# A two-layer trunk with hierarchical experts: the router reads the residual sum, and the expert groups and their loads take another order

**Trace summary.** One profiled execution on the slowest core, in us unless ns is written; L12 is line 12 of the kernel. 1 busy time (PEld: TensorE's weight loads), 2 busy tenths in 40 slices (PEclk: granted clock), 3 DMA queues, 4 the chain that ended last, 5 costly groups with the idle time before them and its releaser, 6 DMA issues.

```text
span 1044.2 us, 13222 instructions
## 1 busy us (share of the span) xinstructions
PE 873.0 (84%) x5572; PEld 583.7 (56%) x5572; DVE 304.0 (29%) x674; ACT 177.0 (17%) x387; POOL 26.5 (3%) x50
## 2 busy tenths in 40 slices
PE   4999999998986985679859998999998699567883
PEld 1787757876862442244338886587886345224321
DVE  2111323222557120101161233232346712110105
ACT  2101323210122110001021033142002211100001
POOL 0200000000000000000010000000000000000000
PEclk9899999999979998879979999999999889878997
DMA  9946963586648999999998315676555799999992
GB/s 378 409 181 276 384 242 125 205 286 249 280 189 327 432 426 430 430 412 396 426 422 348 148 34 198 274 293 242 161 242 192 292 430 429 428 428 428 427 426 106
DMA packets 38518, 324.48 MB, mean 311 GB/s; under 512 B 4920, under 2 KB 5048, under 8 KB 9392
## 3 DMA queue, kind: packets, MB, share of 16 engines
q1 hardware_dynamic: 34816, 313.02, 73.0%
q0 software_dynamic: 3200, 9.09, 2.7%
q10 hardware_dynamic: 432, 1.40, 0.3%
HBM read 321.06 MB, written 2.42 MB: 310 GB/s over the span
## 4 chain that ended last, share of the span: by engine, by line
PE 67%; DMA 21%; DVE 6%; issue 3%; ACT 3%; SPq 1%; DVEq 0%; ACTq 0%
DMA expert_gate_up<-in_w_gu 18%; PE ps L853 13%; PE ps L735 10%; PE ps L761 7%; PE ps L1014 6%; PE ps L928 5%; PE ps L1000 5%; PE ps L664 3%; PE ps L685 3%; DMA dense<-in_w_ada 2%; PE ps L875 2%; PE ps L965 2%; PE ps L823 2%; PE ps L705 2%; PE ps L886 2%
## 5 line engine op out<-in xcount | busy, mean ns | idle before, releaser
L853 PE MATMUL ps<-expert_gate_up,gathered_even 128*32 128x512 f32 x640 | 98.2, 679 | 57.6 <-DMA expert_gate_up<-in_w_gu 55.6
L735 PE MATMUL ps<-hT,dense 128*128 128x256 f32 x512 | 115.9, 385 | 0.0
L735 PEld LDWEIGHTS ps<-hT,dense 128*128 128x128 f32 x512 | 97.4, 193 | 16.1 <-issue 2.8
L853 PEld LDWEIGHTS ps<-expert_gate_up,gathered_even 128*32 128x32 f32 x640 | 28.9, 123 | 125.0 <-issue 125.0
L853 PE MATMUL ps<-expert_gate_up,gathered_odd 128*32 128x512 f32 x512 | 81.0, 592 | 7.1 <-DMA expert_gate_up<-in_w_gu 5.2
L761 PE MATMUL ps<-dense,hT 128*128 128x256 f32 (+1 forms) x320 | 69.4, 381 | 1.7 <-ACT hT L1130 1.7
L664 PE MATMUL ps<-dense,cond 128*32 128x256 f32 x768 | 55.3, 418 | 15.8 <-ACT cond L1223 11.8
L875 PE MATMUL ps<-expert_down,hiddenT 128*32 128x512 f32 x576 | 65.5, 594 | 2.3 <-ACT hiddenT L1194 2.3
L761 PEld LDWEIGHTS ps<-dense,hT 128*128 128x128 f32 x320 | 60.7, 201 | 10.4 <-ACT hT L1130 2.5
L1591 DVE TENSOR_TENSOR hidden<-hidden,ps 128x256 f32<-128x256 f32 x18 | 7.6, 421 | 200.8 <-ACT hidden L1190 200.8
L1014 PE MATMUL ps<-dense,zT 128*128 128x256 f32 x256 | 57.9, 388 | 4.2 <-DMA dense<-in_w_out 2.9
(11 more groups left out here) (239 smaller groups left out, 1029.2 us busy)
## 6 DMA issues: line engine op xcount, KB each, us to landing
expert_gate_up<-in_w_gu SPq DMA_DIRECT2D x64, 2048.0 KB, 18.2
expert_down<-in_w_dn SPq DMA_DIRECT2D x64, 1024.0 KB, 20.4
dense<-in_w_ada SPq DMA_DIRECT2D x48, 1024.0 KB, 9.1
dense<-in_w_in SPq DMA_DIRECT2D x28, 1024.0 KB, 11.8
dense<-in_w_o SPq DMA_DIRECT2D x8, 1024.0 KB, 6.1
dense<-in_w_out SPq DMA_DIRECT2D x8, 1024.0 KB, 4.8
dense<-in_w_c SPq DMA_DIRECT2D x4, 1024.0 KB, 28.4
dense<-in_w_uq SPq DMA_DIRECT2D x4, 576.0 KB, 6.0
```

Of the source, the lines that this page charges most:

```text
L735: last = mm(b[:, m * 256:(m + 1) * 256], w[:, k, m * P:(m + 1) * P], hT[:, k, :], start=(k == 0), stop=(k == KD - 1))
L853: last = mm(ps[32 * j:32 * j + 32, bank, :], xg[n % 2][:, k, at_ + j * CAP:at_ + (j + 1) * CAP], w_gu[BUFFER[held[j]]][:, k, :], start=(k ...
```

**Starting point.**

| what | value |
|---|---|
| median of 3 runs | 1045.0 us (1041.93 to 1045.13) |
| the profiled execution, and its span | 1046.35 us, 1044.2 us |
| PE busy | 873.0 us (84%) |
| DVE busy | 304.0 us (29%) |
| HBM read, and the mean rate | 321.06 MB, 310 GB/s |
| waits on gate and up loads in the chain that ended last | 18% of the span |
| slices 11 to 20 of 40 (about 261 to 522 us), GB/s | 280 189 327 432 426 430 430 412 396 426 |

**Reference program.**

```python
xp = layer_norm(DEEPNORM_ALPHA * xp + g1 * y, ln1_g[l], ln1_b[l])
y = hierarchical_moe(modulate(xp, sh2, sc2), *moe_w)
xp = layer_norm(DEEPNORM_ALPHA * xp + g2 * y, ln2_g[l], ln2_b[l])

def modulate(x, shift, scale):
    y = layer_norm_plain(x) * (1.0 + scale.astype(jnp.float32)) + shift.astype(jnp.float32)

def hierarchical_moe(h, rg_w, rg_b, re_w, re_b, w_gate, w_up, w_down):
    g_logits = (h @ rg_w + rg_b).astype(jnp.float32)
    e_logits = (h @ re_w + re_b).astype(jnp.float32)
    ... # best group of four, best two of its eight experts, their weights in combine
    hid = jax.nn.silu(jnp.einsum('bsd,edf->bsef', h, w_gate)) * jnp.einsum('bsd,edf->bsef', h, w_up)
    hid = hid * combine[..., None].astype(h.dtype)
    return jnp.einsum('bsef,efd->bsd', hid, w_down)
```

**Patch.** The router no longer reads the modulated second norm. Both norms and the modulation are linear in the residual sum once mean and deviation are known, so GpSimd folds scale, shift and the first norm's columns into a router matrix for each request, and TensorE multiplies the transposed residual sum by it between the output projection's matmuls; VectorE applies the deviations and offsets afterwards. The tokens are no longer transposed back: they are made row by row from the second norm with scale and shift rows, 1 MB of loads each for a layer.

Groups are now ten. Group 0 holds experts 0 and 1, each with 32 places for either request, gathered straight from the second norm; group 1 holds experts 2 to 5. Groups 2, 3 and 4 hold two experts of 64 places each, and these and the rest come by load, so the fixed experts are the six that fill the six buffers at first. The gate and up matmuls of group 1 stand ahead of the down matmuls of group 0. The loads of the six experts after the fixed ones are issued as six of gate and up, then six of down. The sort is done by small matmuls with a permutation.

```diff
@@ -32,22 +32,24 @@
 CAP = 32
 EPI = 4
 SLOTS = 6
-FIXED = 2 * EPI
+FIXED = SLOTS
 FREE = NE - FIXED
 CHUNK = 2 * EPI * CAP
 MAX_ROUNDS = 2 * P // CAP
-
-
-GROUPS = 9
+HEAVY = 6
+NEAR = 2
+OWN = NEAR * CAP
+HELD = 2 * NEAR + FIXED - NEAR + FREE
+
+
+GROUPS = 10
 SPLIT = 5
-FIRST_OF = (0, 4, 8, 10, 12, 16, 20, 24, 28)
-CHUNK_OF = (0, 0, 1, 1, 2, 2, 3, 3, 4)
-COLUMN_OF = (0, 128, 0, 128, 0, 128, 0, 128, 0)
-CHUNKS = 5
-GROUPS_OF = ((0, 1), (2, 3), (4, 5), (6, 7), (8,))
-PLACES_OF = ((0, 8), (8, 12), (12, 20), (20, 28), (28, 32))
-WIDE = 1
-PAIRS = (2, 3)
+TILES = ((0, 1, 0, 1), (2, 3, 4, 5), (6, 6, 7, 7), (8, 8, 9, 9), (10, 10, 11, 11), (12, 13, 14, 15),
+         (16, 17, 18, 19), (20, 21, 22, 23), (24, 25, 26, 27), (28, 29, 30, 31))
+BY_REQUEST = 1
+CHUNKS = 6
+PLACES_OF = (((0, 2, 32),), ((2, 6, 32),), ((6, 10, 64),), ((10, 12, 64), (12, 16, 32)), ((16, 24, 32),),
+             ((24, 32, 32),))
 ALPHA = float((2 * DEPTH) ** 0.25)
 LN_EPS, RMS_EPS = 1e-5, 1e-6
 NEG_INF = -1e30
...
 
-            def four_experts(l, a):
+            def next_experts(l, first, end):
 
                 with ExitStack() as hold:
-                    which = [whose(hold, e) for e in range(a, a + EPI)]
-                    for g in range(group_of(a), group_of(a + EPI - 1) + 1):
-                        for e in sorted(set(tiles(g))):
-                            main_load(l, e, which[e - a])
-                        for e in sorted(set(tiles(g))):
-                            main_down(l, e, which[e - a])
+                    which = [whose(hold, e) for e in range(first, end)]
+                    for e in range(first, end):
+                        main_load(l, e, which[e - first])
+                    for e in range(first, end):
+                        main_down(l, e, which[e - first])
 
...
@@ -530,31 +568,31 @@
                     if (kind, i) == ("ada", gap_ada(l)[0] + 3):
                         sp.wait_ge(z_ready, 8 * (l + 1))
                         gate_up_load(l, M[l], 5)
+                        down_load(l, M[l], 5)
+                        first_down(l, 3)
                         first_gate_up(l, 3)
-                        first_down(l, 3)
                     dense_load(l, kind, i)
                 first_gate_up(l, 4)
                 first_down(l, 4)
-                k, v = nth(l, ("tokens", 1))
-                sp.wait_ge(filled[k], v + 1)
-                down_load(l, M[l], 5)
-                for e in (6, 7):
-                    main_load(l, e)
-                for e in (6, 7):
-                    main_down(l, e)
                 sp.wait_ge(order_ready, l + 1)
-                for a in range(FIXED, FIRST_OF[SPLIT + 1], EPI):
-                    four_experts(l, a)
+                with ExitStack() as hold:
+                    which = [whose(hold, e) for e in range(6, 12)]
+                    for e in range(6, 12):
+                        main_load(l, e, which[e - 6])
+                    for e in range(6, 12):
+                        main_down(l, e, which[e - 6])
+                for g in range(5, SPLIT + 1):
+                    next_experts(l, TILES[g][0], TILES[g][-1] + 1)
                 sp.wait_ge(rounds_ready, l + 1)
                 r_more = sp.value_load(rounds[0:1, 0:1], min_val=0, max_val=MAX_ROUNDS - 1)
                 with sp.If(r_more > 0):
                     with sp.Fori(0, r_more) as r:
                         extra_loads(l, r)
                     sp.wait_ge(*reached(X[l], "done", 1))
-                for a in range(FIRST_OF[SPLIT + 1], NE, EPI):
-                    four_experts(l, a)
+                for g in range(SPLIT + 1, GROUPS):
...
+            def over_features(first, half, quarter, out):
+
+                TT = nc.gpsimd.tensor_tensor
+                src = wr[:, first:first + 2 * third].rearrange("p (a k e) -> p a k e", a=4, k=KD)
+                fold = wr[:, half:half + third].rearrange("p (a k e) -> p a k e", a=4, k=4)
+                link(TT(fold, src[:, :, 0:4, :], src[:, :, 4:8, :], ALU.add))
+                again = wr[:, quarter:quarter + third // 2].rearrange("p (a k e) -> p a k e", a=4, k=2)
+                link(TT(again, fold[:, :, 0:2, :], fold[:, :, 2:4, :], ALU.add))
+                TT(wr[:, out:out + 4 * RW].rearrange("p (a e) -> p a e", a=4), again[:, :, 0, :], again[:, :, 1, :],
+                   ALU.add).then_inc(sums_ready, 1)
+
+            def route_weights(l):
+
+                TT = nc.gpsimd.tensor_tensor
+                wide = lambda c: c.unsqueeze(3).to_broadcast(grid)
+                both = lambda c: c.unsqueeze(1).unsqueeze(3).to_broadcast(grid)
+                mean_ = means[:, :, :].unsqueeze(2).to_broadcast(grid)
+                b, n = nth(l, ("g", 7))
+                pool.wait_ge(drained[b], n + 1)
+                pool.wait_ge(cols_ready, 4 if l == 0 else 8)
+                pool.wait_ge(small_in, SMALL_LOADS * 16 * (l + 1))
+                router = rw[:, :, :].unsqueeze(1).to_broadcast(grid)
+                TT(part[0], router, wide(cols[:, 3, :, :]), ALU.mult)
+                link(TT(part[1], router, wide(cols[:, 2, :, :]), ALU.mult))
+                over_features(0, 2 * third, third, third + third // 2)
+                b, n = nth(l, ("sums", 0))
+                pool.wait_ge(drained[b], n + 1)
+                link(TT(part[0], part[0], mean_, ALU.subtract))
+                TT(part[1], part[0], both(ln1c[:, 0, :]), ALU.mult)
+                link(TT(part[2], part[0], both(ln1c[:, 1, :]), ALU.mult))
+                over_features(third, 0, 2 * third, 2 * third + third // 2)
+
+            def centred_weights(l):
+
+                mean_ = means[:, :, :].unsqueeze(2).to_broadcast(grid)
+                b, n = nth(l, ("sums", 1))
+                pool.wait_ge(drained[b], n + 1)
+                nc.gpsimd.tensor_tensor(part[0], part[1], mean_, ALU.subtract).then_inc(weights_ready, 1)
...
+                centred_weights(l)
+                pool.wait_ge(out_drained, 8 * (l + 1))
+                load_rows(pool, l, 4, scale2, rows2_in)
+                pool.wait_ge(x1_ready, 2 * l + 2)
+                b, n = nth(l, ("route", 1))
+                pool.wait_ge(filled[b], n + 1)
+                load_rows(pool, l, 3, shift2, rows2_in)
                 if l:
...
+            def sums(l, n):
+
+                pe.wait_ge(sums_ready, 2 * l + n + 1)
+                b = bank_for(l, ("sums", n))
+                at_ = (3 + 2 * n) * (KD * RW)
+                signal(l, ("sums", n), mm(b[:, 0:4 * RW], const[:, C_ONES:C_ONES + P], wr[:, at_:at_ + 4 * RW],
+                                          start=True, stop=True))
+
+            def turn_t(l, s, c):
+
+                pe.wait_ge(t_ready, 8 * l + 4 * s + 2 * c + 2)
+                transposes(l, ("tT", s, c), [t_res[:, s, (4 * c + j) * P:(4 * c + j + 1) * P] for j in range(4)])
 
             def router(l, s):
 
-                evacuated(l, ("h2T", s, 0), ("h2T", s, 1))
                 b = bank_for(l, ("route", s))
+                weights = wr[:, 0:2 * KD * RW].rearrange("p (s k e) -> p s k e", s=2, k=KD)
                 for k in range(KD):
-                    last = mm(b[:, 0:RW], h2T[:, s, k, :], rw[:, k, :], start=(k == 0), stop=(k == KD - 1))
+                    if k % 4 == 0:
+                        evacuated(l, ("tT", s, k // 4))
+                    last = mm(b[:, 0:RW], tT[:, k, :], weights[:, s, k, :], start=(k == 0), stop=(k == KD - 1))
                 signal(l, ("route", s), last)
 
             def count(l, s):
...
+            def gather_first(w, s):
...
-                    for k in (2 * f, 2 * f + 1):
+                    for k in range(4 * c, 4 * c + 4):
+                        at_ = k % 4 * OWN
+                        last = mm(ps[:, FIRST_BANK[s][c], at_:at_ + OWN], xh2[:, s, k * P:(k + 1) * P],
+                                  sel[:, 0, s, 0:OWN].bitcast(F32), start=True, stop=True)
+                    last.then_inc(w["xg_filled"], 1)
...
@@ -1016,71 +1177,90 @@
                     last.then_inc(out_filled, 1)
 
                 a0 = gap_ada(l)[0]
-                for i in range(4):
-                    output(0, i)
+                output(0, 0)
+                output(0, 1)
+                sums(l, 1)
+                output(0, 2)
+                output(0, 3)
+                turn_t(l, 0, 0)
                 output(1, 0)
+                turn_t(l, 0, 1)
                 if l == 0:
                     turn(6)
-                for i in range(1, 3):
-                    output(1, i)
-                turn_hidden2(l, 0)
+                output(1, 1)
+                router(l, 0)
+                output(1, 2)
+                turn_t(l, 1, 0)
+                count(l, 0)
                 output(1, 3)
-                pe.wait_ge(small_in, SMALL_LOADS * 16 * (l + 1))
-                router(l, 0)
-                pe.wait_ge(out_drained, 8 * l + 6)
-                turn_tokens(l, 0)
                 ada(l, a0)
+                turn_t(l, 1, 1)
+                router(l, 1)
```

(206 more changed lines are left out.)

550 lines of the change are left out of this document (316 added, 234 removed).

**Forecast.** Loading was taken to bound each layer from the first buffer release: 12 us less, 4.5 us later, so 7.5 us earlier, less some 3 us idle, leaves about 4.5 us a layer, 9 us in all: 1036 us, range 1026 to 1046.

**Effect.** The kernel needs nearly the same time, 0.5% more.

The changed kernel takes 1049.37 us (median of 10 runs, 1048.1 to 1053.93); the kernel before took 1044.28 us in the runs beside it. The ratio is 1.005, with a 95% interval from 1.0032 to 1.0068: it is slower by about half a per cent. The profiled execution was the shortest of the ten, 1048.1 us with a span of 1046.3 us; the one of before, 1046.35 us, was among the longer of its kind.

What follows compares the result with a forecast made beforehand.

Steps and rivals of the forecast that it cites:

- The bound: From the first use of the experts to the layer's end, loading sets the pace, at 433 GB/s after the first release.
- the extra group: Expert stage: its added TensorE time is hidden by the later, load-bound groups; no size given.
- the three pair groups: First twelve experts: three pair groups instead of two, named among the small steps that could slow TensorE; no separate size.
- The first release: First gate and up product of each layer frees its buffers about 7.5 us earlier.
- The way from the last output product to the first gate and up product: Second norm, its transposes and the modulation leave the way to the router: an estimated 12 us less.
- The transposes and the router: With the count, they stand between the output products, which end an estimated 4.5 us later.
- the second release: After tokens, half-width gather and a 7.1 us product, about 12.5 us; 9.7 us of loading leaves engines idle some 3 us.
- its half width: Gather before the second release: half-width, set against 3.8 us at full width; no separate time given.
- The sum: About 4.5 us of gain remain in each layer, 9 us in all.
- The way to the other side: Small steps make TensorE consume the first twelve experts too slowly, buffers come free later: 1052 us; slower given 0.14.
- late scale and shift rows: Tokens made from these rows are one of the small steps that could delay the buffers; no separate size.
- the sort: One of the small steps that could slow TensorE on the first twelve experts; no separate size.

**Why the prediction was wrong.**

The prediction was a gain of 9 us, to 1036 us; the kernel became 5.1 us slower (1049.37 against 1044.28 us). The main cause: the first gate and up product of the experts came 10.5 to 12.3 us earlier, but it now frees the buffers of two experts only, and the next product freed its buffers 23 us later. The DMA engines, whose pace sets the time of the expert stage, had 9.7 us of work for those 23 us, and moved nothing from 325 to 335 us. With the tokens and the gather taken out of the way between the two products, by giving the second group tokens that were already there (not its own), the kernel took 1022.31 us instead of 1049.37.

- **The bound.** The prediction said that loading sets the pace from the first release of buffers on, and that the layer's end moves with that moment. The first half held: from 340 to 560 us the engines moved 423 to 433 GB/s after the change in every window that was read, so the extra group and the three pair groups were hidden behind them. The second half was too simple: what counts is the moment from which the engines never run dry again.
- **The first release.** It was forecast 7.5 us earlier and came 12.3 us earlier in layer 0 (312.6 against 324.9 us). The mechanism was right, and the terms were off. The way from the last output product to the first gate and up product became 14.8 us shorter (14.0 against 28.8 us), where 12 us were forecast. The transposes and the router made the output products 2.9 us longer, not 4.5 us, and these had started 2.6 us earlier (255.66 against 258.30 us), of which the prediction said nothing. The first gate and up product took 2.2 us more up to its release (9.3 against 7.1 us). One trace fixes the size only roughly: with only the load order of the later experts put back the first release came at 314.5 us, and with a quarter of the scale and shift rows at 317.3 us.
- **The step that failed: the second release.** The prediction put it about 12.5 us after the first, with 3 us of empty engines. It was 23.0 us in layer 0 and 23.6 us in layer 1. In layer 0, 5.9 us passed from the first release to the gather (the matmuls that pick the second group's tokens), 7.06 us in the gather, 0.56 us between gather and product, and 9.30 us in the product. With its product of 7.1 us the forecast left 5.4 us for tokens and gather together; they took 13.5 us. The tokens were late, as VectorE had stood idle for 4.58 us behind a copy of sorted expert numbers before it began them. The gather was expected to gain from its half width over the 3.8 us of a full one, and does not: at the same clock it takes 3.77 us. And both gather and product were priced at full clock, while TensorE, idle ahead of the gather, was granted half of it (0.50).
- **The sum.** If the second release has to fit the 9.7 us that the first covers, the engines are full for good from 335.6 - 9.7 = 325.9 us in layer 0 and 836.9 - 9.7 = 827.2 us in layer 1, against first releases at 324.9 and 823.8 us before. All these times count from the start of the kernel, so the 3.4 us of layer 1 hold the 1.0 us of layer 0: 3.4 us later in all, where 9 us of gain had been forecast. The two profiled spans differ by 2.1 us (1044.2 and 1046.3 us) and the medians by 5.1 us, so the sum is good to a few microseconds, not better. By itself layer 0 did not lose: the last addition of its experts' output starts at 529.13 us after the change and at 530.38 us before, and the kernel before moved only 398 GB/s from 440 to 480 us, where the changed one moved 430.
- **The way to the other side.** The prediction named a longer string of small steps (late scale and shift rows, the sort, three pair groups) through which buffers come free later, at 1052 us. That buffers came free too late was right, and so nearly was the time. Of the three, the sort alone acted, by the copy ahead of the tokens: the tokens began right behind that copy without a wait for the rows, and the pair groups were hidden behind the loads.

What parts of the change are worth follows from single edits. With tokens and gather moved ahead and all else kept, the changed kernel takes 1029.18 us, 1.4% less than the kernel before, so the change as a whole pays once the second release is near; neither the router nor the size of the first group was put back alone. With the loads put back to pairs alone it takes 1057.39 us, so six gate and up loads ahead of six down loads are worth 8 us. With three quarters of the added scale and shift rows left out it takes 1050.59 us, so their bytes are not the loss.

The Trainium skill, Perfetto Trace Analysis, section Optimization Strategy, advises to take the gaps on the engine that should be saturated and to find the semaphore that each one waits on, and what instruction raises it. This case's trace agrees: the queue's wait of 22.0 us on group 1's product pointed at the cause, while the chain that ended last pointed at a wait of 24.16 us for a down load. With the down loads put ahead of later gate and up loads the kernel became 8.0 us slower.

**What to carry to other kernels.**

When loads recycle a ring of buffers, an earlier first release is worth only as much as the next release lets it be: for each release, compare the bytes that it frees, divided by the loaded rate, with the time to the next one. By the same sum a smaller first group shortens the time that its successor may take; another size of the first group wasn't tried here. Before blaming a new cost, look at the order of instructions on the engine that feeds the late step, since moving a few lines was worth 20 us here.

**What the runs showed of the hardware that was not expected.**

Gathering half as many columns did not take less time. The second group's gather with 128 columns took 3.77 us for 32 matmuls at full clock, in the run whose second group was given tokens that were already there, and a later gather of the changed kernel with 256 columns took 3.83 us, also for 32 matmuls at full clock. In both, each matmul has its own 128x128 weight load, and these loads fill the time: in that gather's stretch PEld, the loading of weights into TensorE, was busy for 3.64 of 3.80 us (columns: us, then busy of PE, PEld, DVE, ACT, POOL, then granted clock, DMA share, GB/s).

```profile
324.60:328.40 3.80, 3.76 (x32) 3.64 (x32) 2.08 (x16) 2.69 (x10) 0.00 (x0) 1.00 1.02 435
```

The Trainium skill, TensorE: Matmul & The Clock Gate, section LDWEIGHTS (loading the stationary operand), gives the time of a weight load as its columns divided by 1.2, in ns; an estimate from that is 107 ns for 128 columns. The measured spacing at full clock, 3.77 us / 32 = 118 ns, is near it; at the lower clock below it is 7.06 us / 32 = 221 ns, twice that, and there the measurement decides.

In the changed kernel the same gather ran at a granted clock of 0.50, the lower of the two levels (1.2 GHz), and took 7.06 us:

```profile
312.40:318.50 6.10, 0.69 (x2) 0.30 (x3) 4.35 (x7) 4.30 (x5) 0.00 (x0) 0.88 0.84 309
318.50:325.50 7.00, 6.98 (x32) 6.89 (x32) 2.09 (x16) 3.03 (x10) 0.00 (x0) 0.50 0.78 332
326.00:331.00 5.00, 4.86 (x28) 1.42 (x32) 1.81 (x11) 0.00 (x0) 0.00 (x0) 0.53 0.00 0
```

TensorE was busy for 0.69 of the 6.10 us before, waiting for the tokens, and the clock stayed low until about 331 us, into the product behind. With tokens and gather moved ahead TensorE came to this gather straight from a product, and most of its matmuls took 0.28 us each instead of 0.41 us. So the late tokens cost twice: once as a wait, and once as 3.3 us in the gather and some 2.2 us in the product (9.30 us, against 7.11 us for the first product of the kernel before, at full clock).
